# Hybrid encoder trunk on one core: in a head step TensorE weights the step before first, then waits for the exponential and turns its weights

## The chip, the cores and the metric

The kernel runs on 1 core of one Trainium2 chip. The metric is device time in microseconds (us). The time of the kernel before is the median of 3 runs. Engines are named as in the profile: PE is TensorE (PEld its weight loads), DVE is VectorE, ACT is ScalarE, POOL is GpSimd, SP is SyncE.

## The reference, cut to what matters

Two layers over 512 tokens of width 1024. Each layer normalises `x`, projects it, runs 16 attention heads in three groups (A: 6 dilated-window heads, B: 6 latent-attention heads, C: 4 neighbourhood heads), projects the normalised head outputs back and adds them to `x`. Then comes a channel mixer: a dense SwiGLU in the first layer, a mixture of 8 experts with the top 2 in the second. What matters here is one head, for a block of 128 queries:

```python
s = jnp.einsum('bhqd,bhkd->bhqk', q, k) * scale + bias
p = jax.nn.softmax(s, axis=-1)
o = jnp.einsum('bhqk,bhkd->bhqd', p, v)
```

The softmax's division is done behind the second product, on the 128 x 64 output of a block.

## The kernel before, in words

All five engines run programs written out by hand; the only order is that of each engine's own program, and semaphores between them. The front of a layer (norm, projections), the heads, the output projection and the channel mixer follow one another, and PE works in all of them.

The heads are cut into steps. A step `g` is one head and one block of 128 queries, so there are 16 x 4 = 64 steps (`STEPS`) a layer. Heads go in pairs, eight steps a pair: pairs 0 to 2 are of kind A, 3 to 5 of kind B, 6 and 7 of kind C. What happens to a step:

- PE, `scores(g)`: 128 x 512 scores into a PSUM bank (lines 753 and 754 for A and C, lines 748 to 750 for B). It is issued two steps ahead, in step `g - 2`.
- DVE, `row_max(l, g)`: adds the bias strip (A, C) and takes the row maximum (line 1340, or 1332 for B), then negates it (line 1343).
- ACT, `expo(l, g)`: the exponential with that maximum as its bias, into one of three buffers `pr` (line 1115).
- PE, `turn((l, "PT", g), ...)`: four transposes of the 128 x 512 weights into a bank (line 650, x4). It waits for the exponential of `g`.
- ACT for an even `g` (line 1147), DVE for an odd one (line 1483): a copy of the turned weights from the bank to one of two buffers `pt`. On DVE it stands behind `row_max` of `g + 2`.
- PE, `weigh(g)`: the turned weights times the values, four products of 128 x 128 (line 773; the trace records each twice, so x8). It waits for that copy.
- DVE, `head_out`: after the four blocks of a head, the division (lines 1349, 1354).

Before the change, PE's program in step `g` was `scores(g + 2)`, the turn of `g`, `weigh(g - 1)`. Behind these, in some steps, stands a piece of the preparation of the next pair (`prep`): in steps 0 to 3 of pairs 0, 1, 5 and 6 half a projection (line 665, four products, x8 in the trace); in the odd steps of pairs 2, 3 and 4 four transposes of 96-column rows (line 650 with 128*96). All other steps have none. After the last step come two `weigh` without scores between them, since the last two steps have no scores to issue.

The banks are taken in turn from six (`ROT`), by a list of jobs that the change leaves as it is; scores, turns and preparations take them, `weigh` writes to two banks of its own.

Of the kernel before, what the change touches and what calls it, by code (L numbers as in the profile page):

```python
# [132 lines left out]
def prep_jobs(p):  # L133
    if PAIRS[p][0] == "B":
        return [(("qk", p, w, i), "Q") for i in range(2) for w in range(2)]
    return [(("qk", p, w), "Q") for w in (1, 0)]


def prep_at(p, k):

    js = prep_jobs(p)
    at = [1, 3, 5, 7] if len(js) == 4 else [1, 3]
    return [js[at.index(k)]] if k in at else []
# [68 lines left out]
def trunk(nc, a):  # L212
# [3 lines left out]
    with ctx:  # L216
# [411 lines left out]
        def _(pe):  # L628
            pe.wait_ge(ident_in, 16)

            def take(*name):

                n = J.at[name]
                if n >= ROT:
                    pe.wait_ge(emptied[J.who[n - ROT]], J.nth[n - ROT])
                return ps[:, n % ROT, :]
# [5 lines left out]
            def emptied_upto(*name):  # L642
                pe.wait_ge(emptied[J.who[J.at[name]]], J.emptied(*name))

            def turn(job, srcs):

                b = take(*job)
                for i, s in enumerate(srcs):
                    w = s.shape[1]
                    last = nc.tensor.transpose(b[0:w, i * P:(i + 1) * P], s, ident)  # L650
                last.then_inc(filled, 1)
# [32 lines left out]
            def prep(l, name, ks=range(ND)):  # L684
                p, w = name[1], name[2]
                kind, pp = PAIRS[p]
                if kind == "B":
                    h = 2 * pp + name[3]
                    src = kvn4 if w else qn4
                    turn((l,) + name, [src[:, t, h, 0:QKB] for t in range(NT)])  # L690
                    return
                key = (l, "qk" + kind)
                arrived(key)
                cols_times((l,) + name, wview(key), (WA if kind == "A" else WC) * w + P * pp, ks)
# [10 lines left out]
            for l in range(LAYERS):  # L705
# [30 lines left out]
                def scores(g):  # L736
                    h, t = divmod(g, NT)
                    p, i = divmod(h, 2)
                    kind = PAIRS[p][0]
                    if t == 0:  # L740
                        for name, _ in prep_jobs(p):
                            if kind != "B" or name[3] == i:
                                emptied_upto(l, *name)
                    b = take(l, "S", g)
                    if kind == "B":
                        at = slice(t * P, (t + 1) * P)
                        q, k = qkh[0:QKB, p % 2, 0, i, at], qkh[0:QKB, p % 2, 1, i, :]
                        nc.tensor.matmul(b[:, :], q, kl4[0:QKB, p % 2, i, :], start=True, stop=False)
                        nc.tensor.matmul(b[:, :], ql4[0:QKB, p % 2, i, at], k, start=False, stop=False)
                        nc.tensor.matmul(b[:, :], q, k, start=False, stop=True).then_inc(filled, 1)  # L750
                        return
                    q = qkh[:, p % 2, 0, i, t * P:(t + 1) * P]
                    nc.tensor.matmul(b[:, :], q, kl4[:, p % 2, i, :], start=True, stop=False)  # L753
                    nc.tensor.matmul(b[:, :], q, qkh[:, p % 2, 1, i, :], start=False, stop=True).then_inc(filled, 1)  # L754
# [3 lines left out]
                def weigh(g):  # L758

                    h, t = divmod(g, NT)  # L760
                    p, i = divmod(h, 2)
                    kind, pp = PAIRS[p]
                    emptied_upto(l, "PT", g)
                    if t == 0 and l * NH + h >= 2:
                        pe.wait_ge(o_out, l * NH + h - 1)
                    ob = ps[:, ROT + h % 2, :]
                    for k in range(NT):
                        if kind == "B":
                            v = kvn4[:, k, 2 * pp + i, HD:160]
                        else:  # L770
                            c = P * pp + (WA if kind == "C" else 0)
                            v = vac3[:, k, c:c + P]
                        last = nc.tensor.matmul(ob[:, t * P:t * P + v.shape[1]], pt[:, g % 2, k * P:(k + 1) * P], v,  # L773
                                                start=(k == 0), stop=(k == NT - 1))
                    last.then_inc(pv_done, 1)

                for g in range(STEPS):
                    p = g // 8
                    if g + 2 < STEPS:
                        scores(g + 2)  # L780
                    pe.wait_ge(emptied["X"], l * STEPS + g + 1)
                    turn((l, "PT", g), [pr[:, g % 3, k * P:(k + 1) * P] for k in range(NT)])
                    if g:
                        weigh(g - 1)
                    if p + 1 < len(PAIRS) and PAIRS[p + 1][0] == "B":
                        for name, _ in prep_at(p + 1, g % 8):
                            pe.wait_ge(rope_ready, l + 1)
                            prep(l, name)
                    elif p + 1 < len(PAIRS):
                        for name, _ in prep_at(p + 1, g % 8 + 1):  # L790
                            prep(l, name, range(0, ND // 2))
                        for name, _ in prep_at(p + 1, g % 8):
                            prep(l, name, range(ND // 2, ND))
# [899 lines left out]
```

## Time and profile before

| | |
|---|---|
| median of 3 runs | 2578.53 us (2574.91 to 2580.36) |
| the profiled execution's own time | 2579.52 us |
| its span (first to last instruction) | 2577.8 us |
| PE busy | 2473.0 us (96% of the span) |
| DVE busy | 656.0 us (25%) |
| ACT busy | 511.0 us (20%) |
| mean granted clock of PE | 0.982 |

The span is what the trace covers; the profiled execution's own time is 1.7 us more. Busy shares are means over stages with different limits, so the heads have to be read by themselves: they lie between about 133 and 323 us in the first layer and between about 904 and 1083 us in the second. In a timeline a row is: start in us, duration in us, engine, line, operation, output <- input, shapes, count, and in brackets the idle time of the engine before it and what ended that. A row with x4 or x8 is that many instructions in a run, and its duration ends with the last of them, which overlaps the next row; the distance between the starts of two rows is what the first one costs PE.

### The profile page before, as it was taken

What the parts mean: (1) busy time and instruction counts of PE and PEld (TensorE: products, weight loads), DVE (VectorE), ACT (ScalarE), POOL (GpSimd) and SP (SyncE); (2) the same over time, 40 slices, a digit from 0 to 9 for tenths busy, and PEclk for the clock granted to TensorE, in tenths of its full rate; (3) what the DMA queues carried; (4) which work ended last, traced back from release to release, by engine and by line L of the source; (5) the groups of instructions that cost most, each with busy time, mean ns of one, the idle gap of its engine ahead of it and who ended that gap; (6) DMA issues with size and microseconds to landing.
All of it is one profiled execution on the core that took longest, in us unless ns stands there. A gap on an engine that the chain in (4) does not pass through costs nothing.

```text
span 2577.8 us, 38680 instructions
## 1 busy us (share of the span) xinstructions
PE 2473.0 (96%) x16200; PEld 2159.0 (84%) x16201; DVE 656.0 (25%) x1405; ACT 511.0 (20%) x1034; POOL 115.9 (4%) x100
## 2 busy tenths in 40 slices
PE   7999998999999999898989999999989999999997
PEld 5658746888886578647989999999989999999996
DVE  2256534343642255522010000000000010100104
ACT  1145422222421245411001001001010010100102
POOL 2021100000001030101000000000000000000001
PEclk9999998999999999999999999999999999999999
DMA  7201354333130210335875656768766767887883
GB/s 258 82 20 29 97 179 128 99 98 123 67 107 27 82 41 8 119 128 207 309 291 192 240 222 229 273 256 300 295 256 258 291 239 291 304 310 294 319 301 117
DMA packets 202898, 482.32 MB, mean 187 GB/s; under 512 B 4833, under 2 KB 31600, under 8 KB 202336
## 3 DMA queue, kind: packets, MB, share of 16 engines
q1 hardware_dynamic: 192240, 430.41, 45.4%
q0 software_dynamic: 8304, 40.82, 5.0%
q10 hardware_dynamic: 2176, 8.39, 0.8%
q8 instruction: 153, 2.51, 0.4%
q14 instruction: 25, 0.20, 0.0%
HBM read 460.98 MB, written 35.39 MB: 193 GB/s over the span
## 4 chain that ended last, share of the span: by engine, by line
PE 80%; issue 2%; DVE 1%; ACT 0%; DMA 0%; another core or an unknown queue 0%; POOL 0%; DVEq 0%; ACTq 0%
PE ps L922 34%; PE ps L937 17%; PE ps L821 10%; PE ps L657 6%; PE ps L832 4%; PE ps L665 3%; PE ps L773 2%; PE ps L650 2%; PE ps L906 1%; PE ps L890 1%; PE ps L878 0%; PE ps L1005 0%; DMA attention_arena<-padded_bias 0%; PE ps L753 0%; PE ps L754 0%
## 5 line engine op out<-in xcount | busy, mean ns | idle before, releaser
L922 PE MATMUL ps<-hT,attention_arena 128*128 128x128 f32 (+4 forms) x4096 | 526.1, 287 | 33.9 <-issue 33.9
L922 PEld LDWEIGHTS ps<-hT,attention_arena 128*128 128x128 f32 x4096 | 511.1, 194 | 35.7 <-issue 35.7
L1616 DVE TENSOR_TENSOR attention_arena<-ps,attention_arena 128x256 f32<-128x256 f32 x224 | 95.2, 425 | 1216.6 <-ACT attention_arena L1209 1216.6
L922 PE MATMUL ps<-hT,weight_ring 128*128 128x128 f32 (+4 forms) x3072 | 388.8, 283 | 1.2 <-issue 1.2
L922 PEld LDWEIGHTS ps<-hT,weight_ring 128*128 128x128 f32 x3072 | 376.9, 191 | 1.3 <-issue 1.2
L1209 ACT ACTIVATE attention_arena<-ps 128x256 f32<-128x256 f32 x224 | 86.1, 384 | 1130.3 <-PE ps L922 1130.2
L937 PE MATMUL ps<-attention_arena 128*128 128x128 f32 (+4 forms) x2048 | 266.0, 283 | 0.0
L657 PE MATMUL ps<-weight_ring,hT 128*128 128x384 f32 (+3 forms) x768 | 259.7, 499 | 3.3 <-DVE hT L1238 1.7
L937 PEld LDWEIGHTS ps<-attention_arena 128*128 128x128 f32 x2048 | 254.1, 191 | 0.0
L657 PEld LDWEIGHTS ps<-weight_ring,hT 128*128 128x128 f32 x768 | 147.6, 194 | 106.9 <-issue 63.2
L821 PE MATMUL ps<-x_high,w_parts 128*128 128x512 f32 x704 | 223.9, 399 | 5.5 <-ACT x_high L1104 5.5
L937 PE MATMUL ps<-attention_arena,weight_ring 128*128 128x128 f32 (+4 forms) x1536 | 199.8, 283 | 0.1
L937 PEld LDWEIGHTS ps<-attention_arena,weight_ring 128*128 128x128 f32 x1536 | 190.6, 191 | 0.3 <-issue 0.3
L821 PEld LDWEIGHTS ps<-x_high,w_parts 128*128 128x128 f32 x704 | 133.3, 189 | 36.8 <-issue 5.9
L650 PE MATMUL ps<-tables,attention_arena 128*128 128x128 f32 (+1 forms) x840 | 128.4, 285 | 36.6 <-DVE attention_arena L1263 15.5
L650 PEld LDWEIGHTS ps<-tables,attention_arena 128*128 128x128 f32 (+1 forms) x840 | 106.2, 146 | 63.7 <-issue 28.4
L665 PE MATMUL ps<-hT,weight_ring 128*128 128x512 f32 x320 | 146.5, 604 | 0.0
L821 PE MATMUL ps<-x_low,w_parts 128*128 128x512 f32 x352 | 138.3, 393 | 0.0
L773 PE MATMUL ps<-attention_arena 128*128 128x128 f32 (+1 forms) x1024 | 135.2, 275 | 0.4
L773 PEld LDWEIGHTS ps<-attention_arena 128*128 128x128 f32 x1024 | 124.3, 192 | 2.4 <-DVE attention_arena L1483 1.8
L1104 ACT CAST w_parts<-attention_arena 128x1024 fp32r<-128x1024 f32 (+1 forms) x88 | 73.8, 839 | 227.4 <-DVE attention_arena L1398 107.8
L665 PEld LDWEIGHTS ps<-hT,weight_ring 128*128 128x128 f32 x320 | 59.9, 195 | 62.7 <-issue 62.2
(203 smaller groups left out, 1842.5 us busy)
## 6 DMA issues: line engine op xcount, KB each, us to landing
attention_arena<-in_e_w_dram SPq DMA_DIRECT2D x96, 2048.0 KB, 12.2
weight_ring<-in_e_w_dram SPq DMA_DIRECT2D x72, 2048.0 KB, 12.2
weight_ring<-in_w_dram SPq DMA_DIRECT2D x22, 1024.0 KB, 6.8
weight_ring<-in_w_dram SPq DMA_DIRECT2D x4, 2816.0 KB, 9.7
weight_ring<-in_w_o_dram SPq DMA_DIRECT2D x4, 2048.0 KB, 8.1
attention_arena<-rows_by_slot POOLq DMA_DIRECT2D x8, 1024.0 KB, 11.3
results_by_slot<-attention_arena ACTq DMA_DIRECT2D x8, 1024.0 KB, 9.8
weight_ring<-in_w_in_dram SPq DMA_DIRECT2D x2, 3072.0 KB, 10.5
```

Of the source, the lines that this page charges most:

```text
L650: last = nc.tensor.transpose(b[0:w, i * P:(i + 1) * P], s, ident)
L657: last = nc.tensor.matmul(b[:, 0:n], lhsT[:, k, t * P:(t + 1) * P], w[:, k, c0:c0 + n], start=(k == 0), stop=(k == kt - 1))
L665: last = nc.tensor.matmul(b[:, :], w[:, k, c0:c0 + P], hT3[:, k, :], start=(k == 0), stop=(k == ND - 1))
L773: last = nc.tensor.matmul(ob[:, t * P:t * P + v.shape[1]], pt[:, g % 2, k * P:(k + 1) * P], v, start=(k == 0), stop=(k == NT - 1))
L821: last = nc.tensor.matmul(b, w5[:, j % WS, w, k, :], xx[:, k, :], start=(k == 0 and w == 1), stop=(k == ND - 1 and xx is xh3 and w == 0))
L832: last = nc.tensor.matmul(banks[t], h[:, t * P:(t + 1) * P], v[:, j, :], start=(f == 0 and n == 0), stop=(f == FT - 1 and n == 2))
L890: last = nc.tensor.transpose(ps[:, 6 + i % 2, (2 * k + r) * P:(2 * k + r + 1) * P], rows[:, r, (2 * i + k) * P:(2 * i + k + 1) * P], ident)
L922: last = nc.tensor.matmul(ps[:, f % 2, m * UNIT:m * UNIT + n], w[:, k, i * P:(i + 1) * P], XT[:, k, 0:n], start=(k == 0), stop=(k == ND - 1))
L937: last = nc.tensor.matmul(ps[:, 2 + d // 2, at:at + n], w[:, i, d * P:(d + 1) * P], eh[:, f % EHS, 0:n], start=(f == 0 and d % 2 == 0), st ...
L1104: nc.scalar.copy(dst, src).then_inc(high_made, 1)
L1209: nc.scalar.activation(esil[:, f % 2, :], ps[:, f % 2, 0:UNIT], ACT.Silu).then_inc(e_silu, 1)
L1616: tt(eh[:, f % EHS, :], ps[:, f % 2, UNIT:2 * UNIT], esil[:, f % 2, :], ALU.mult).then_inc(gu_free, 1)
```

## The change

In every step PE's `weigh(g - 1)` moves ahead of the wait for the exponential and the turn of `g`. Nothing else moves: the programs of ACT, DVE, POOL and SP are the same, and so is the order in which banks are taken.

```diff
                     if g + 2 < STEPS:
                         scores(g + 2)
+                    if g:
+                        weigh(g - 1)
                     pe.wait_ge(emptied["X"], l * STEPS + g + 1)
                     turn((l, "PT", g), [pr[:, g % 3, k * P:(k + 1) * P] for k in range(NT)])
-                    if g:
-                        weigh(g - 1)
                     if p + 1 < len(PAIRS) and PAIRS[p + 1][0] == "B":
```

On PE, steps 15 and 16 of the first layer (the last of pair 1 and the first of pair 2, both without preparation), before (the waits stand in brackets; `banks_emptied_by_act` and `banks_emptied_by_dve` at line 773 are the copies of the turned weights):

```order
L753 MATMUL ps<-k_low,qk_high 128x512 [waits banks_emptied_by_dve]
L754 MATMUL ps<-qk_high 128x512
L650 MATMUL ps<-tables,attention_arena 128x128 [waits banks_emptied_by_act,exponentials_done]
L650 MATMUL ps<-tables,attention_arena 128x128 x3
L773 MATMUL ps<-attention_arena 128x128 [waits banks_emptied_by_act]
L773 MATMUL ps<-attention_arena 128x128 x3
L753 MATMUL ps<-k_low,qk_high 128x512 [waits banks_emptied_by_dve]
L754 MATMUL ps<-qk_high 128x512
L650 MATMUL ps<-tables,attention_arena 128x128 [waits banks_emptied_by_dve,exponentials_done]
L650 MATMUL ps<-tables,attention_arena 128x128 x3
L773 MATMUL ps<-attention_arena 128x128 [waits banks_emptied_by_dve]
L773 MATMUL ps<-attention_arena 128x128 x3
```

The same two steps now:

```order
L753 MATMUL ps<-k_low,qk_high 128x512 [waits banks_emptied_by_dve]
L754 MATMUL ps<-qk_high 128x512
L773 MATMUL ps<-attention_arena 128x128 [waits banks_emptied_by_act]
L773 MATMUL ps<-attention_arena 128x128 x3
L650 MATMUL ps<-tables,attention_arena 128x128 [waits banks_emptied_by_act,exponentials_done]
L650 MATMUL ps<-tables,attention_arena 128x128 x3
L753 MATMUL ps<-k_low,qk_high 128x512 [waits banks_emptied_by_dve]
L754 MATMUL ps<-qk_high 128x512
L773 MATMUL ps<-attention_arena 128x128 [waits banks_emptied_by_dve]
L773 MATMUL ps<-attention_arena 128x128 x3
L650 MATMUL ps<-tables,attention_arena 128x128 [waits banks_emptied_by_dve,exponentials_done]
L650 MATMUL ps<-tables,attention_arena 128x128 x3
```

Between the turn of a step and its `weigh` there stood the `weigh` of the step before, the scores of a later step and the next turn; now only the scores stand there (and the preparation, in steps that have one). The end of the heads of the first layer on PE, before:

```order
L753 MATMUL ps<-k_low,qk_high 128x512
L754 MATMUL ps<-qk_high 128x512
L650 MATMUL ps<-tables,attention_arena 128x128 x4
L773 MATMUL ps<-attention_arena 128x128 x4
L650 MATMUL ps<-tables,attention_arena 128x128 x4
L773 MATMUL ps<-attention_arena 128x128 x4
L650 MATMUL ps<-tables,attention_arena 128x128 x4
L773 MATMUL ps<-attention_arena 128x128 x8
```

And now:

```order
L753 MATMUL ps<-k_low,qk_high 128x512
L754 MATMUL ps<-qk_high 128x512
L773 MATMUL ps<-attention_arena 128x128 x4
L650 MATMUL ps<-tables,attention_arena 128x128 x4
L773 MATMUL ps<-attention_arena 128x128 x4
L650 MATMUL ps<-tables,attention_arena 128x128 x4
L773 MATMUL ps<-attention_arena 128x128 x4
L650 MATMUL ps<-tables,attention_arena 128x128 x4
L773 MATMUL ps<-attention_arena 128x128 x4
```

Here the last three `weigh` follow directly on the turn that each of them reads by way of its copy.

## Rows read from the trace of the kernel before

**Rows 1.** Windows of the heads of both layers: busy us (x instructions) by engine, PEclk, DMA, GB/s.

```profile
133.30:322.60 189.30, 184.34 (x1096) 141.17 (x1096) 108.45 (x278) 93.94 (x213) 33.26 (x26) 0.99 0.16 50
903.60:1082.50 178.90, 177.76 (x1080) 137.48 (x1078) 102.53 (x259) 90.65 (x205) 30.33 (x20) 1.00 0.12 35
```

**Rows 2.** Waits of PE over the whole span: us in total, times, longest us.

```profile
PE ps L650 <- ACT attention_arena L1115: 8.2, 4, 3.8
```

**Rows 3.** Timeline of layer 0, pair 2: a plain step, then one with four transposes.

```profile
195.68 0.48 PE L753 MATMUL ps<-k_low,qk_high 128*128 128x512 f32 x1
...
196.24 0.60 PE L650 MATMUL ps<-tables,attention_arena 128*128 128x128 f32 x4
...
196.67 1.06 PE L773 MATMUL ps<-attention_arena 128*128 128x128 f32 x8
196.87 0.59 ACT L1147 COPY attention_arena<-ps 128x512 f32<-128x512 f32 x1 [0.51 <-PE ps L650]
...
197.49 0.48 PE L753 MATMUL ps<-k_low,qk_high 128*128 128x512 f32 x1
...
198.03 0.60 PE L650 MATMUL ps<-tables,attention_arena 128*128 128x128 f32 x4
...
199.36 0.60 PE L650 MATMUL ps<-tables,attention_arena 128*96 128x128 f32 x4
...
199.72 0.48 PE L753 MATMUL ps<-k_low,qk_high 128*128 128x512 f32 x1
```

**Rows 4.** Timeline of layer 0, pair 1: a weigh that waited for its copy.

```profile
192.22 0.69 DVE L1483 COPY attention_arena<-ps 128x512 f32<-128x512 f32 x1
...
192.97 0.97 PEld L773 LDWEIGHTS ps<-attention_arena 128*128 128x128 f32 x8 [0.30 <-DVE attention_arena L1483]
...
193.88 0.48 PE L753 MATMUL ps<-k_low,qk_high 128*128 128x512 f32 x1
```

**Rows 5.** Timeline of layer 0, start of the B scores: an even step's turn, then an odd one's.

```profile
208.58 0.60 PE L650 MATMUL ps<-tables,attention_arena 128*128 128x128 f32 x4
...
210.61 0.60 PE L650 MATMUL ps<-tables,attention_arena 128*128 128x128 f32 x4
...
211.94 0.60 PE L650 MATMUL ps<-tables,attention_arena 128*96 128x128 f32 x4
...
212.29 0.47 PE L748 MATMUL ps<-k_low,qk_high 96*128 96x512 f32 x1
...
213.08 0.60 PE L650 MATMUL ps<-tables,attention_arena 128*128 128x128 f32 x4
```

**Rows 6.** Timeline of layer 0, the end of the heads.

```profile
317.19 0.60 PE L650 MATMUL ps<-tables,attention_arena 128*128 128x128 f32 x4
...
317.62 1.06 PE L773 MATMUL ps<-attention_arena 128*128 128x128 f32 x8
...
318.52 0.60 PE L650 MATMUL ps<-tables,attention_arena 128*128 128x128 f32 x4
...
319.94 0.60 PE L650 MATMUL ps<-tables,attention_arena 128*128 128x128 f32 x4
...
320.58 0.69 DVE L1483 COPY attention_arena<-ps 128x512 f32<-128x512 f32 x1 [1.15 <-PE ps L650]
```

**Rows 7.** Timeline of layer 0, pair 0: half a projection, and the scores behind it.

```profile
156.35 3.60 PE L665 MATMUL ps<-hT,weight_ring 128*128 128x512 f32 x8
...
159.39 0.80 PE L753 MATMUL ps<-k_low,qk_high 128*128 128x512 f32 x1
```

**Rows 8.** Timeline, pair 7 of each layer: the turn that waited for its exponential.

```profile
315.25 0.66 PE L650 MATMUL ps<-tables,attention_arena 128*128 128x128 f32 x4 [0.71 <-ACT attention_arena L1115]
...
1074.97 0.66 PE L650 MATMUL ps<-tables,attention_arena 128*128 128x128 f32 x4 [0.53 <-ACT attention_arena L1115]
```

**Rows 9.** Windows of 8 us with PE partly idle, outside the steps.

```profile
896.00:904.00 8.00, 6.60 (x13) 3.31 (x13) 2.17 (x9) 2.93 (x7) 0.00 (x0) 0.57 0.00 0
...
1158.00:1166.00 8.00, 5.13 (x45) 3.92 (x43) 3.87 (x26) 2.08 (x3) 0.00 (x0) 0.98 1.03 396
```

## The prediction, made before the changed kernel was timed

> **What bounds the kernel now.** I call the four transposes of step g its turn, and the products of turned weights and values its weigh. First I looked at the two stretches of the heads [rows 1]: PE is busy 184.3 of 189.3 us in the first layer and 177.8 of 178.9 in the second, at a granted clock of 0.99 and 1.00. DVE is busy 57% of them and ACT 50 to 51%. So PE's own stream ends last, and there is next to nothing for a better order to fill. Second, the waits of PE: for the exponential it waited 8.2 us in four places [rows 2], of which two are the single waits of [rows 8], 0.71 and 0.53 us; the other two, 7.0 us together, stand at step 0 of each layer, where there is no weigh yet to put in front. Third, the timeline of a plain step, one without preparation [rows 3]: the scores start at 195.68, the turn at 196.24, the weigh at 196.67 and the next scores at 197.49, with no gap. The step costs 1.81 us, from turn to turn 1.79; I use 1.80. The parts are 0.56 for scores, 0.43 for a turn, 0.82 for a weigh in front of scores.
>
> What the reader is to see in [rows 3] is the copy on ACT: it starts 0.63 us after its turn started and takes 0.59. In the order of before it has a whole step, 1.80 us, until its weigh is due. That cover is what the change takes away.
>
> **What the change does to each step.** No instruction is added or taken out, and ACT, DVE, POOL and SP have the programs they had, with no DMA moved. On PE the weigh of g - 1 is put ahead of the turn of g. Two things follow.
>
> The wait for the exponential now stands behind 0.82 us more of PE work. That is a gain where PE waited for it. The wait for the copy comes earlier: between the start of a turn and its weigh stand only the rest of the turn (0.43) and the scores (0.56), 0.99 us in a plain step. The copy needs more.
>
> The chain from one turn to the next, when the copy ends last, is worked out like this:
> - Turn's start to copy's start: 0.63 on ACT [rows 3]; on DVE 0.64, from 319.94 to 320.58 [rows 6], where DVE had nothing else to do.
> - The copy: 0.59 on ACT [rows 3], 0.69 on DVE [rows 6].
> - End of the copy to the weigh: 192.22 + 0.69 = 192.91, and the weight load started at 192.97 [rows 4]: 0.06.
> - A weigh that had to wait takes 0.91 to the next scores (192.97 to 193.88, [rows 4]), 0.09 more than one that did not, since its first weights are not loaded ahead.
> - A weigh in front of a turn takes 0.90 instead of 0.82 (317.62 to 318.52, [rows 6]): 0.08 more.
>
> The sum is 0.63 + 0.59 + 0.06 + 0.91 + 0.08 = 2.27 us for a copy on ACT (even g), and 0.64 + 0.69 + 0.06 + 0.91 + 0.08 = 2.38 for one on DVE (odd g). A plain step of 1.80 thus grows by 0.47 or by 0.58. The weigh of such a step waits about 0.3 or 0.4 us; the rest is the lost load ahead and the 0.08.
>
> The 64 weighs of a layer, by what stands between the turn that they need and them:
> - 16 have half a projection in between: 159.39 - 156.35 = 3.04 us [rows 7] of cover, which hides either copy. Cost 0. These are the weighs of steps 0 to 3 of pairs 0, 1, 5 and 6.
> - 13 have A or C scores alone, copy on ACT (the even ones of steps 4 to 7 of pairs 0, 1 and 6, three of pair 2, step 46, and 56, 58, 60): 13 x 0.47 = 6.1.
> - 10 have A or C scores alone, copy on DVE (5, 7, 13, 15, 45, 47, 53, 55, 57, 59): 10 x 0.58 = 5.8.
> - 2 (17 and 19) have the four transposes of a preparation and A scores, copy on DVE. Before, turn to turn is 198.03 to 199.72 plus 0.56 = 2.25 [rows 3]; now the chain of 2.38. 2 x 0.13 = 0.3.
> - 10 have B scores alone, copy on ACT (22 to 38 even, 44). From turn to turn 210.61 - 208.58 = 2.03 before [rows 5], since B scores take 0.79 (212.29 to 213.08). Now 2.27. 10 x 0.24 = 2.4.
> - 10 have transposes (0.35, 211.94 to 212.29) and B scores, copy on DVE (21 to 39 odd). Cover 0.43 + 0.35 + 0.79 = 1.57, against 0.64 + 0.69 + 0.06 = 1.39 for the copy. Hidden; cost 0. Its cover is 0.18 us deep: if DVE came to such a copy later than that, each would cost the difference.
> - The last 3 (61, 62, 63) have nothing in between. From the turn of 61 to the weigh of 63 it was 317.19 to 320.58 + 0.69 + 0.06 = 321.33, 4.14 us [rows 6]. Now 2.38 + 2.27 + 1.39 = 6.04. Cost 1.9.
>
> That is 6.1 + 5.8 + 0.3 + 2.4 + 1.9 = 16.5 us a layer. Back come the waits that these longer steps swallow: the exponential of [rows 8], 0.71 and 0.53, and three weighs a layer that were late by about 0.32 already, as the one in [rows 4] (its step took 2.13, not 1.80): 0.96. So 16.5 - 1.67 = 14.8 in the first layer and 16.5 - 1.49 = 15.0 in the second, 29.8 in all. What follows the heads (division, output projection, channel mixer) depends on their end and begins that much later; nothing beside them is waiting to take the time back.
>
> The trace does not show scores followed by a weigh, or a 128-column turn followed by scores. Where the copy ends last they cost nothing of their own, only cover. In the hidden steps I take 0 for them; the nearest rows, 0.56 for scores in front of a turn and 0.36 for transposes in front of scores [rows 3], give no reason for more than some hundredths either way.
>
> The sum is made against the profiled execution, 2579.5 us (1.7 of it outside its span): 2579.5 + 29.8 = 2609.3. The median of the three runs is 1.0 lower, so I predict **2609 us**.
>
> **Bounds of the unknown costs.** Lower end: if a weigh that waits loses no load ahead (0.09) and pays nothing for standing in front of a turn (0.08), 38 weighs a layer cost 0.17 less, 12.9 in all, and the time is 2596. Upper end: if each copy comes 0.15 us later than its turn allows, because ACT still runs an exponential or DVE a row maximum when the bank is full, the same 38 cost 5.7 more a layer, 2621.
>
> **Rivals.**
>
> *The wait for the exponential was the limit* (not slower). If in most steps the exponential and not PE's stream ended last, the weigh in front would fill that wait, and copies would be early enough. For it: PE did wait for the exponential. Against it: only the two waits of [rows 8] can be filled. It decides if the copy lands within 0.99 us of its turn's start in plain steps, against 1.22 to 1.33 before the wait is even seen. Its time is 2579.5 - 1.67 - 1.49 = 2576.3, a change of 0.12%; a measurement of this kernel can tell about 0.2% (5.2 us) from none.
>
> *The copies queue up behind other work* (slower still). Copies on DVE stand behind the row maximum of g + 2. The order gives DVE more time than before, since the scores of g + 2 now stand 0.9 us further ahead of the turn, and DVE is 57% busy, so I think not. If each of the 22 DVE copies above came 0.7 us late (the length of one), a layer would lose 12 x 0.7 and, behind the cover of 0.18, 10 x 0.52: 13.6 more, so 2636.
>
> *The clock falls.* With 1.80 us of work in steps of 2.27 to 2.38, PE is busy for 76 to 79% of a plain step. The rows show 1.00 in the heads now, 0.98 in a window in which PE was busy 5.13 of 8 us, and 0.57 behind a long wait [rows 9]; short gaps have left the clock up, so I give this little. If PE went to its lower level (1.2 of 2.4 GHz) in all steps without a projection, the 25 A and C steps a layer would take 3.60 instead of some 2.3, and the 20 B steps some 4.5 instead of some 2.4: 25 x 1.3 + 20 x 2.1 = 75 a layer, 2759 at full price. It begins to cost once the granted clock of such a stretch is under about 0.78. The Trainium skill speaks for this rival, in "TensorE: Matmul & The Clock Gate", section "A second HAM failure mode: psum-queue depth-cycling": frequent small idle spells between groups of matmuls can make the clock swing between its levels. By that rule the time would lie between my sum and the full price; the trace does not agree so far, with 0.98 at 64% busy.
>
> **How the numbers follow.** My forecast of a wait for the copy has a chance of 0.82; the copies that queue up 0.08; the clock 0.05; the exponential as the limit 0.05. The likeliest case gives 2609, and its bounds 2596 and 2621. I set the range to 2594 to 2623, 2 us over the bounds on either side for the spread of the runs themselves (2574.9 to 2580.4). Slower by over 0.2% holds all but the last case: 0.95. That case is mostly within 0.2%: 0.03, and 0.02 for faster.
>
> **What would show it.** In the profile after, the heads should be 204 and 194 us long instead of 189.3 and 178.9 [rows 1], at the same clock, with PE idle some 11 us more in each (13 x 0.29, 10 x 0.40, 10 x 0.06 and the end). A new wait of line 773 on ACT (line 1147) and on DVE (line 1483) should stand among PE's waits, some 0.3 to 0.4 us each, some 25 and 25 times over both layers in plain steps, less in the B steps, 0.8 to 0.9 three times at each end. The waits of [rows 8] should be gone, and steps with a projection should keep their length. I am wrong if plain steps stay near 1.80 us, if the B steps with transposes grow, or if the clock in the heads falls.

## The result and the profile after

The changed kernel takes 2608.47 us (median of 3 runs, 2606.48 to 2610.23) against 2578.53 before: 29.9 us slower. The ratio on record is 1.0113, with a 95% interval of 1.0099 to 1.0127; here and below such a ratio can differ from the quotient of the two medians by some hundredths of a per cent. The forecast was 2609 and a loss of 29.8.

The two stretches of the heads, as in [rows 1] and cut at the same places of the program (busy us by engine, PEclk, DMA share, GB/s):

```profile
133.30:337.70 204.40, 192.10 (x1096) 140.73 (x1096) 110.11 (x277) 93.31 (x213) 33.21 (x26) 0.99 0.18 56
915.30:1109.30 194.00, 185.26 (x1080) 136.96 (x1078) 104.07 (x259) 89.97 (x205) 30.29 (x20) 1.00 0.11 32
```

The lengths are 204.4 and 194.0 instead of 189.3 and 178.9; the loss is in the heads, and the clock there is what it was, 0.99 and 1.00. DVE and ACT are busy for as long as before within 2%. From the first scores of a layer to the first transpose of its output projection it is 195.51 us before (133.29 to 328.80) and 210.65 after in the first layer, 196.58 and 210.65 in the second: 29.2 us in all. Busy time of PE grew too (184.3 to 192.1, 177.8 to 185.3), though it has no instruction more: part of each wait is counted as busy, as the last section works out, so the waits in the list below are shorter than what they cost.

PE's waits in the heads (us in total, times, longest us), of the view in [rows 2]:

```profile
PE ps L773 <- DVE attention_arena L1483: 10.0, 26, 0.8
PE ps L650 <- ACT attention_arena L1115: 7.6, 2, 3.8
PE ps L773 <- ACT attention_arena L1147: 6.8, 28, 0.7
```

The weigh (line 773) now waits 54 times for a copy of turned weights, on DVE and on ACT. The wait for the exponential (line 1115) is left at step 0 of the two layers; the two waits of [rows 8] are gone.

Three plain steps of the first layer, steps 4 to 6 (the columns are those of a timeline):

```profile
161.37 0.60 PE L650 MATMUL ps<-tables,attention_arena 128*128 128x128 f32 x4
...
161.73 0.48 PE L753 MATMUL ps<-k_low,qk_high 128*128 128x512 f32 x1
162.01 0.59 ACT L1147 COPY attention_arena<-ps 128x512 f32<-128x512 f32 x1 [0.59 <-PE ps L650]
162.04 0.40 PE L754 MATMUL ps<-qk_high 128*128 128x512 f32 x1
...
162.65 1.16 PE L773 MATMUL ps<-attention_arena 128*128 128x128 f32 x8 [0.21 <-ACT attention_arena L1147]
...
163.64 0.60 PE L650 MATMUL ps<-tables,attention_arena 128*128 128x128 f32 x4
...
164.28 0.69 DVE L1483 COPY attention_arena<-ps 128x512 f32<-128x512 f32 x1 [0.21 <-PE ps L650]
...
165.03 1.16 PE L773 MATMUL ps<-attention_arena 128*128 128x128 f32 x8 [0.31 <-DVE attention_arena L1483]
...
166.02 0.60 PE L650 MATMUL ps<-tables,attention_arena 128*128 128x128 f32 x4
```

This answers to [rows 3]. Read the chain from turn to turn: the turn starts at 161.37, its copy at 162.01 and ends at 162.60, the weigh starts at 162.65 and takes 0.99, the next turn starts at 163.64. That is 2.27 us by way of ACT, and 163.64 to 166.02 is 2.38 by way of DVE, where it was 1.79.

The end of the heads of the first layer, which answers to [rows 6]:

```profile
330.47 0.60 PE L650 MATMUL ps<-tables,attention_arena 128*128 128x128 f32 x4
331.11 0.69 DVE L1483 COPY attention_arena<-ps 128x512 f32<-128x512 f32 x1 [0.91 <-PE ps L650]
...
331.86 1.16 PE L773 MATMUL ps<-attention_arena 128*128 128x128 f32 x8 [0.78 <-DVE attention_arena L1483]
...
332.85 0.60 PE L650 MATMUL ps<-tables,attention_arena 128*128 128x128 f32 x4
...
335.12 0.60 PE L650 MATMUL ps<-tables,attention_arena 128*128 128x128 f32 x4
...
336.50 1.16 PE L773 MATMUL ps<-attention_arena 128*128 128x128 f32 x8 [0.78 <-DVE attention_arena L1483]
```

With no scores between a turn and its weigh PE waits for the whole copy, and from the turn of step 61 (330.47) to the last weigh (336.50) it is 6.03 us.

### The profile page after: what moved, and what is told of

Read it like the earlier page. It is cut to its first block, busy times and chain, and to the rows that moved or that the text cites. A ratio compares the mean times of both kernels' runs of the same rounds, so it can differ in the third digit from the quotient of the medians.

```text
span 2604.8 us, 38680 instructions
## 1 busy us (share of the span) xinstructions
PE 2483.8 (95%) x16200; PEld 2156.3 (83%) x16201; DVE 659.3 (25%) x1405; ACT 509.5 (20%) x1034; POOL 115.6 (4%) x100
## 4 chain that ended last, share of the span: by engine, by line
PE 80%; issue 2%; DVE 2%; ACT 1%; DVEq 0%; ACTq 0%
PE ps L922 33%; PE ps L937 16%; PE ps L821 10%; PE ps L657 6%; PE ps L832 4%; PE ps L665 3%; PE ps L773 2%; PE ps L650 2%; PE ps L906 1%; PE ps L878 1%; PE ps L890 1%; DVE attention_arena L1483 0%; PE ps L1005 0%; ACT attention_arena L1147 0%; ACT attention_arena L1033 0%
## 5 line engine op out<-in xcount | busy, mean ns | idle before, releaser
L773 PE MATMUL ps<-attention_arena 128*128 128x128 f32 (+1 forms) x1024 | 141.8, 281 | 16.8 <-DVE attention_arena L1483 10.0
L650 PE MATMUL ps<-tables,attention_arena 128*128 128x128 f32 (+1 forms) x840 | 122.8, 282 | 35.5 <-DVE attention_arena L1263 15.2
```

## The experiments

The theory is the prediction's: a weigh is late because only the scores stand between its turn and it, and the copy takes longer. The main rival that the trace after leaves open is that the order costs by itself: a weigh in front of a turn, with its weights not loaded ahead, would make every step longer whatever the copy does. The changes below are against the kernel before or the changed one, as said.

**The weigh of two steps before.** Against the kernel before:

```diff
+                    if g > 1:
+                        weigh(g - 2)
                     pe.wait_ge(emptied["X"], l * STEPS + g + 1)
                     turn((l, "PT", g), [pr[:, g % 3, k * P:(k + 1) * P] for k in range(NT)])
-                    if g:
-                        weigh(g - 1)
...
+                weigh(STEPS - 2)
                 weigh(STEPS - 1)
```

Two buffers `pt` are still enough, since the weigh that frees a buffer stands ahead of the turn whose copy fills it again.

> The weigh stays ahead of the wait for the exponential, but it is that of two steps before (g - 2) instead of one, so that its copy has a whole step to land. Copy theory (a weigh waits because its copy is not there yet): plain steps go back to about 1.80 us, PE no longer waits for the copies (10.0 and 6.8 us in the changed kernel), the two waits for the exponential and the late weighs of the kernel before go too; about 2575 to 2578 us. Order rival (it is the order itself that costs, a weigh in front of a turn with its weights not loaded ahead, whatever the copy does): plain steps stay near 2.3 us and the time near 2608.

Measured: 2573.32 us (2569.26 to 2577.79, 11 runs) against 2578.94 (21 runs), a ratio of 0.9981 (0.9972 to 0.9990). The same stretch of the first layer:

```profile
159.97 0.60 PE L650 MATMUL ps<-tables,attention_arena 128*128 128x128 f32 x4
160.33 0.48 PE L753 MATMUL ps<-k_low,qk_high 128*128 128x512 f32 x1
160.61 0.59 ACT L1148 COPY attention_arena<-ps 128x512 f32<-128x512 f32 x1 [0.58 <-PE ps L650]
...
160.87 1.05 PE L773 MATMUL ps<-attention_arena 128*128 128x128 f32 x8
161.76 0.60 PE L650 MATMUL ps<-tables,attention_arena 128*128 128x128 f32 x4
...
162.60 0.69 DVE L1484 COPY attention_arena<-ps 128x512 f32<-128x512 f32 x1
162.67 1.05 PE L773 MATMUL ps<-attention_arena 128*128 128x128 f32 x8
163.56 0.60 PE L650 MATMUL ps<-tables,attention_arena 128*128 128x128 f32 x4
```

The order scores, weigh, turn is the same as in the changed kernel, and a step takes 1.79 and 1.80 us. The weigh at 160.87 starts while the copy of 160.61 still runs, since it reads an older one. No wait of line 773 is listed among PE's waits, so the order rival falls: the same order with a copy that has landed costs nothing. The wait for the exponential still stands there, but smaller:

```profile
PE ps L650 <- ACT attention_arena L1116: 6.5, 3, 3.2
```

Of the two waits of [rows 8] one is left, with 0.34 us. The heads are 193.9 and 193.7 us long, 4.5 less than before, and this although the first projection took 1.1 us longer in the first layer (5.17 us at a granted clock of 0.58, against 4.05 at 0.75). From turn to turn, the steps behind it are 5.7 us shorter in the two layers together: steps 6 and 14 by 0.33 each, step 54 by 0.62, step 59 by 0.37 and 0.50, steps 31, 32, 55 and 60 by 0.1 to 0.2. That is as much as the medians differ by. It is more than the 3.2 us that the prediction counted for the waits and the late weighs, and so the time lies below the 2575 to 2578 that were expected.

**Only where the prediction's price was 0.** In the kernel before, the weigh goes ahead in 26 of 64 steps a layer:

```diff
+                    ahead = g and (PAIRS[(g - 1) // 8][0] == "B" and (g - 1) % 2 == 1 and (g - 1) < 40
+                                   or (g - 1) // 8 in (0, 1, 5, 6) and (g - 1) % 8 < 4 or g == 24 or g == 22)
+                    if ahead:
+                        weigh(g - 1)
                     pe.wait_ge(emptied["X"], l * STEPS + g + 1)
                     turn((l, "PT", g), [pr[:, g % 3, k * P:(k + 1) * P] for k in range(NT)])
-                    if g:
+                    if g and not ahead:
                         weigh(g - 1)
```

> The weigh is put ahead only where the prediction gave it a cost of 0: behind the 16 half projections a layer, and behind 10 of the steps with four transposes and B scores; 26 of 64 weighs a layer. Copy theory: no change, 2578 within 2 us, and no new wait for a copy in those steps. Order rival: 26/64 of the loss of 29.9 us, so about 2590.

Measured: 2580.30 us (10 runs) against 2578.94, a ratio of 1.0004 (0.9994 to 1.0013). PE's waits for a copy in this kernel:

```profile
PE ps L773 <- DVE attention_arena L1487: 1.4, 2, 0.7
```

These are two waits in all, one a layer (at 232.86 and 994.19 us, in pair 3, of which more below), where 52 weighs were moved. The cost of 0 holds behind all projections, and behind the transposes with B scores but for that one step, which is 0.8 us longer in each layer; 2590 is outside the interval.

**Half copies.** Against the changed kernel: each copy in two pieces, and the first two products of a weigh wait for the first piece alone.

```diff
-                        nc.scalar.copy(pt[:, 0, :], b).then_inc(emptied["A"], 1)
+                        nc.scalar.copy(pt[:, 0, 0:2 * P], b[:, 0:2 * P]).then_inc(copied_half["A"], 1)
+                        nc.scalar.copy(pt[:, 0, 2 * P:], b[:, 2 * P:]).then_inc(emptied["A"], 1)
...
-                    emptied_upto(l, "PT", g)
+                    pe.wait_ge(copied_half["AD"[g % 2]], (l * STEPS + g) // 2 + 1)
...
                     for k in range(NT):
+                        if k == 2:
+                            emptied_upto(l, "PT", g)
```

The copy on DVE is cut in the same way.

> The order of the changed kernel; each copy is cut in two of 256 columns, and the first two products of a weigh wait for the first half alone. Copy theory: the first half lands at about 0.63 + 0.38 + 0.06 = 1.07 us behind the turn's start instead of 1.28 (ACT) or 1.39 (DVE), against 0.99 of cover; plain steps become about 2.06 us, the B steps lose their waits, the last three weighs come 0.3 sooner each. That gives back about two thirds of the loss: about 2590. Order rival: no gain, and the extra instructions: 2608 or more.

Measured: 2593.01 us (4 runs) against 2578.94, a ratio of 1.0055 (1.0039 to 1.0070). The copy on ACT and the weigh behind it, in step 4:

```profile
160.93 0.60 PE L651 MATMUL ps<-tables,attention_arena 128*128 128x128 f32 x4
...
161.56 0.37 ACT L1150 COPY attention_arena<-ps 128x256 f32<-128x256 f32 x1 [0.59 <-PE ps L651]
...
161.83 0.38 ACT L1151 COPY attention_arena<-ps 128x256 f32<-128x256 f32 x1
161.99 0.97 PEld L776 LDWEIGHTS ps<-attention_arena 128*128 128x128 f32 x8 [0.43 <-ACT attention_arena L1150]
...
162.99 0.60 PE L651 MATMUL ps<-tables,attention_arena 128*128 128x128 f32 x4
```

The weigh starts 0.06 us behind the end of the first piece, at 161.99, while the second piece still runs. The step is 2.06 us, as expected, and 2.11 by way of DVE, whose piece takes 0.42 us where 0.38 was assumed. Of the loss of 29.9 us 15.9 are back, about half, where two thirds were expected: the piece on DVE is longer, steps 30 and 31 still take 0.3 us more than before, and the last three weighs come 0.25 us sooner each instead of 0.3 (turn of step 61 at 322.54, last weigh at 327.82: 5.28 us, against 6.03 in the changed kernel and 4.14 before).

**Half copies, but the weigh waits for both.** The same without the change of the wait.

> The order of the changed kernel and the copies cut in two, but a weigh waits for both halves as before: the control of the run with halves. Copy theory: a copy in two pieces takes some 0.05 (DVE) to 0.2 us (ACT) longer, which every late weigh pays in full: 2610 to 2620, and the waits at line 773 grow by just that. Order rival: as the changed kernel, 2608, since the copies do not matter.

Measured: 2615.14 us (4 runs), a ratio of 1.0139 (1.0124 to 1.0155).

```profile
160.50 0.60 PE L651 MATMUL ps<-tables,attention_arena 128*128 128x128 f32 x4
...
161.41 0.38 ACT L1149 COPY attention_arena<-ps 128x256 f32<-128x256 f32 x1
161.84 1.16 PE L774 MATMUL ps<-attention_arena 128*128 128x128 f32 x8 [0.27 <-ACT attention_arena L1149]
162.83 0.60 PE L651 MATMUL ps<-tables,attention_arena 128*128 128x128 f32 x4
```

Two pieces end 0.06 us later than one copy, and the wait grows from 0.21 to 0.27, the step from 2.27 to 2.33. A step follows its copy by the hundredth. So what the half copies brought came from the earlier start of the weigh, not from their size. The expectation of up to 0.2 us on ACT was too much. Summed over 38 late weighs a layer it is about 4.6 us. By the two profiles the heads are 6.7 us longer than in the changed kernel, as the medians are; the rest of it is the half projection of step 0, which took 0.9 and 1.2 us longer in this profile, at a granted clock of 0.59 and 0.56 instead of 0.72 and 0.71.

**The half projection of step 0 ahead of its turn.** The waits at step 0, 7.0 us in the kernel before, are the one place where PE waits long for an exponential. Against the kernel before:

```diff
                         scores(g + 2)
+                    if g == 0:
+                        for name, _ in prep_at(p + 1, 1):
+                            prep(l, name, range(0, ND // 2))
...
-                        for name, _ in prep_at(p + 1, g % 8 + 1):
+                        for name, _ in prep_at(p + 1, g % 8 + 1) if g else ():
                             prep(l, name, range(0, ND // 2))
```

> The order of the kernel before, with one thing else put ahead of a wait for the exponential: in step 0 of a layer, where PE waited 3.8 and 3.1 us and has no weigh yet, the half projection of step 0 (line 665) goes ahead of the turn. It needs nothing from that step. By the theory that a piece pays ahead of a wait when its own inputs are long there: the waits at step 0 vanish under 3 to 4 us of projection; 3 to 4.5 us a layer less, about 2570. If the exponentials of the next steps are late as well, part of it comes back in steps 1 and 2: 2574. If nothing is gained: 2578.

Measured: 2574.74 us (11 runs) against 2579.47 (15 runs), a ratio of 0.9983 (0.9974 to 0.9992). That is 4.7 us, where 6 to 9 were expected. The 2574 of the expectation's second case is met in the number alone: its reason, late exponentials in the steps behind, is not in the trace. The projection in the first layer, the waits for its bank, and the windows of the projection in the two layers:

```profile
135.59 6.68 PE L665 MATMUL ps<-hT,weight_ring 128*128 128x512 f32 x8 [1.90 <-DVE small L1343]
```

```profile
PE ps L665 <- DVE small L1343: 4.4, 2, 2.5
```

```profile
135.60:142.10 6.50, 6.50 (x8) 2.60 (x9) 1.65 (x7) 1.61 (x4) 0.00 (x0) 0.53 0.00 0
896.10:901.20 5.10, 5.10 (x8) 2.17 (x9) 1.73 (x7) 1.63 (x4) 0.00 (x0) 0.68 0.00 0
```

Two things were missed. The bank that the projection takes is that of the first scores, so it waits 1.9 and 2.5 us for their row maximum. And behind that idle time of PE it runs at a granted clock of 0.53 and 0.68: 6.5 and 5.2 us instead of 3.04 [rows 7]. By the profile the heads are 1.3 us shorter than before (0.9 longer in the first layer, 2.2 shorter in the second). Where the other 3.4 us of the medians lie stays open: the single profile does not say it, and its heads begin at 131.09 us instead of 133.29, ahead of everything that was changed, so that single profiles differ by 2 us without a cause in the edit.

**Both together.** The weigh of two steps before, and the early half projection.

> The weigh of two steps before ahead of the wait in every step, and the half projection of step 0 ahead of the turn. By the copy theory both gains add, since they lie in different steps: 2 to 3 us from the first and 6 to 9 from the second, about 2567. If the first gain is nothing: as the early projection alone.

Measured: 2568.42 us (2567.22 to 2570.83, 5 runs) against 2579.47, a ratio of 0.9963 (0.9949 to 0.9976). The gains add (5.6 and 4.7 alone, 11.1 together), though not in the shares that were expected (2 to 3 and 6 to 9). The heads are 192.1 and 191.9 us long, 8.1 less than before. This version beats the kernel before and the changed one.

## Why the prediction was right

- **What bounds the kernel.** PE's own stream, with next to nothing for a better order to fill: right, and the time moved the other way. The run two steps behind puts a number to it: 5.7 us in both layers, where the prediction counted 3.2.
- **The chain of a late copy.** 2.27 and 2.38 us were worked out; 2.27 and 2.38 are in the timeline. Its pieces came from places where a weigh had waited by chance in the kernel before [rows 4], and they held: 0.64 + 0.59 + 0.05 + 0.99 and 0.64 + 0.69 + 0.06 + 0.99 in the rows above.
- **How the loss of a step was split.** This part was off. The cover in the new order is not 0.99 us but 0.90 (159.97 to 160.87 two steps behind, where nothing is late), since a turn in front of scores takes 0.36 and not 0.43; that makes up for the 0.08 that a weigh in front of a turn costs more. So a plain step loses 0.38 or 0.48 us by the late start and 0.10 by the late first weights, where 0.3 or 0.4 for the wait and 0.17 for the rest were given. The sum is the same, since the chain of a late copy runs over the copy and not over the scores.
- **The classes of steps.** B scores alone were given 2.27 instead of 2.03, transposes with B scores no cost. The turns of steps 22 to 24 in the changed kernel:

```profile
214.91 0.60 PE L650 MATMUL ps<-tables,attention_arena 128*128 128x128 f32 x4
...
217.19 1.04 PE L650 MATMUL ps<-tables,attention_arena 128*128 128x128 f32 x8
...
219.66 0.60 PE L650 MATMUL ps<-tables,attention_arena 128*128 128x128 f32 x4
```

  These are 2.28 and 2.47 us apart, against 2.03 and 2.47 before [rows 5]; most later steps with B scores alone take 2.24. The row with x8 is a turn together with the transposes behind it. Steps with a projection kept their 5.23 us. The run that moved only the weighs of cost 0 shows the zero by itself.
- **The end.** 6.04 us was worked out, 6.03 measured; the last three weighs cost 1.9 us a layer.
- **What the sum left out: a late copy.** In step 31, the last of pair 3, the copy on DVE came later than its turn allowed, and the cover of 0.18 us was too thin, as the prediction said it would be in that case:

```profile
236.03 1.04 PE L650 MATMUL ps<-tables,attention_arena 128*128 128x128 f32 x8
...
237.29 0.69 DVE L1483 COPY attention_arena<-ps 128x512 f32<-128x512 f32 x1
...
238.04 1.13 PE L773 MATMUL ps<-attention_arena 128*128 128x96 f32 x8 [0.27 <-DVE attention_arena L1483]
...
239.00 0.60 PE L650 MATMUL ps<-tables,attention_arena 128*128 128x128 f32 x4
```

  The turn of the same step in the kernel before, and the next one:

```profile
228.50 0.60 PE L650 MATMUL ps<-tables,attention_arena 128*128 128x128 f32 x4
...
231.10 0.63 PE L650 MATMUL ps<-tables,attention_arena 128*128 128x128 f32 x4
```

  From turn to turn it is 2.97 us instead of 2.60; before, too, this step took longer than the 2.47 of its class. Shortly ahead of it ACT has four squares of group A's outputs between two exponentials (line 1033, the first at 230.84 us), and DVE, which waits 1.94 us for ACT there, comes late to its row maximum and its copy. It happens once a layer, 0.37 us, and it is there too that the run with the hidden weighs alone has its two waits.
- **What the sum left out: a weigh.** Step 0 was put at a cost of 0. But the changed order sets the weigh of step 0 in front of the turn of step 1, where no weigh stood before:

```profile
138.80 1.12 PE L650 MATMUL ps<-tables,attention_arena 128*128 128x128 f32 x4 [3.82 <-ACT attention_arena L1115]
...
144.80 1.05 PE L773 MATMUL ps<-attention_arena 128*128 128x128 f32 x8
145.69 0.60 PE L650 MATMUL ps<-tables,attention_arena 128*128 128x128 f32 x4
```

  That weigh takes 0.89 us. Its counterpart is already gone from the reckoning of the end, where three weighs stood in the 4.14 us and two stand in the 6.04, so the sum was short by 0.89 us a layer. Against that stands an error the other way: steps 54, 55, 59 and 60 took 2.41, 1.93, 2.67 and 1.94 us before in the first layer instead of 1.80, and little less in the second; the prediction took back 1.0 and 0.9 us of these delays a layer, and 0.7 more came back.
- **The total.** The heads grew by 15.1 us in the first layer (14.8 worked out) and by 14.1 in the second (15.0). In the second, the half projection behind the wait at step 0 took 4.3 us (911.03 to 915.30, granted clock 0.71) instead of 5.3 (898.31 to 903.60 before, 0.57), which varies from run to run; without it the growth is 15.1. That the total came out so near is in part luck: the weigh left out (0.9) and the late copy (0.4) are nearly balanced by the 0.7 that came back unforeseen and by 0.2 in the B steps. And a difference of medians within 0.1 us of the forecast is chance, since the runs of one kernel spread over 4 us and more.
- **The signs.** The lengths of the heads, the clock and the steps with a projection were as said. PE was to be idle some 11 us more in each stretch; it is 7.3 (5.0 to 12.3) and 7.6 (1.1 to 8.7), and the waits listed in plain steps are 0.2 and 0.3 us instead of 0.3 and 0.4, since part of each wait is counted as busy.
- **The rivals.** The clock did not fall: 0.99 and 1.00 in the heads, with PE working about 77% of a plain step. The rule of the Trainium skill that frequent small idle spells can make the clock swing ("TensorE: Matmul & The Clock Gate", section "A second HAM failure mode: psum-queue depth-cycling") did not apply to idle spells of 0.2 to 0.8 us here. Copies did not queue up, but for the step named above. The exponential was not the limit; the run two steps behind shows what its waits and the late weighs together were worth, 5.7 us.

## What to carry to other kernels

Before a piece of work is put ahead of a wait, look at what that piece itself waits for, and measure the time from its producer's start to its own start along the new order: here 0.90 us of cover stood against 1.28 and 1.39 us of copy. The idea is good with work that has been ready for a whole step (the weigh of two steps before, at no cost in buffers), and best where the wait is long; what looks ready may still wait for its bank. On an engine with next to no idle time a reorder can gain little, but it can lose in every step. How much there is to gain is read from the lengths of like steps and not from the list of waits: the list named two waits of 1.24 us in all, and 5.7 us came back.

## What the runs showed of the hardware

A weigh that waits for its first weights costs 0.09 to 0.10 us over that wait: 0.91 instead of 0.82 us [rows 3, 4], and 0.99 instead of 0.89 in front of a turn (162.65 to 163.64 in the changed kernel, 160.87 to 161.76 two steps behind). The idle time in the brackets is not the whole of a wait: in the changed kernel the weigh starts 0.92 us behind its scores (161.73 to 162.65), two steps behind 0.54 (160.33 to 160.87). So it is 0.38 late, of which the bracket has 0.21, as the record of the second half of the scores lasts to 162.04 + 0.40 = 162.44. With the 0.10 that is the 0.48 us by which this step is longer. Cutting a copy of 512 columns in two of 256 cost only 0.06 us until the second landed, on ACT and on DVE alike, since the second starts before the first has ended (161.56 + 0.37 = 161.93, and the second starts at 161.83). The first half projection behind the waits at the head of a layer took from 3.9 us (granted clock 0.77, with half copies, first layer) to 5.4 (0.56, with half copies and the whole wait, second layer), and 6.5 (0.53) where it had been moved ahead, against 3.04 in the steps behind it; it differs from run to run by more than some of the effects sought.
